# Squares of an RMS norm summed over eight blocks by GpSimd, with one TensorE matmul behind

**Trace summary.** The page is one execution under the profiler, slowest core; times in us unless marked ns, Lnnn a source line. Parts: engine busy times, 40 slices in busy tenths (PEclk is TensorE's granted clock), DMA queues, the critical chain, the costliest instruction groups (busy, mean ns, idle before and its releaser), DMA issues.

```text
span 3875.1 us, 51603 instructions; the slowest of 8 cores (3831.7 to 3875.1 us)
## 1 busy us (share of the span) xinstructions
PE 3318.5 (86%) x18184; PEld 1709.4 (44%) x18184; DVE 1438.3 (37%) x2518; ACT 1200.7 (31%) x2346; POOL 239.1 (6%) x190
## 2 busy tenths in 40 slices
PE   2429989887899999999998677675889999999998
PEld 1204545454554444444444343443555444444443
DVE  3513545454552212222213476543552222222222
ACT  1234545443441221111221343332443222232221
POOL 2030000000000000000000132230000000000000
PEclk9669999998999999999998788887999999999999
DMA  7761232358343111110115644448235101111101
GB/s 138 154 196 50 66 92 73 89 146 183 100 121 81 34 44 44 44 44 17 33 39 144 172 147 137 147 116 189 88 131 104 44 1 44 44 44 44 44 1 44
DMA packets 149143, 336.26 MB, mean 87 GB/s; under 512 B 66208, under 2 KB 82720, under 8 KB 141600
## 3 DMA queue, kind: packets, MB, share of 16 engines
q1 hardware_dynamic: 141120, 256.90, 20.8%
q0 software_dynamic: 7776, 76.06, 10.9%
HBM read 256.91 MB, written 115.87 MB: 96 GB/s over the span
## 4 chain that ended last, share of the span: by engine, by line
PE 67%; DMA 11%; DVE 8%; SPq 5%; ACT 4%; issue 3%; DVEq 0%; ACTq 0%; POOL 0%; POOLq 0%
PE ps L525 56%; PE ps L745 5%; SPq L269 4%; DMA xA<-scr_res 2%; PE ps L517 2%; DMA scr_m<-stg 2%; PE ps L672 2%; DMA scr_res<-xA 2%; ACT sq L877 1%; DMA mask<-c_mask 1%; ACT bsh L1015 1%; DMA xB<-scr_res 1%; DVE scr L1552 1%; PE ps L729 1%; DMA yb<-yev 1%
## 5 line engine op out<-in xcount | busy, mean ns | idle before, releaser
L525 PE MATMUL ps<-xn,wgu 128*128 128x512 bf16 x5632 | 1227.0, 379 | 4.0 <-ACT scr L1104 4.0
L525 PEld LDWEIGHTS ps<-xn,wgu 128*128 128x128 bf16 x5632 | 551.3, 98 | 669.5 <-issue 6.6
L1104 ACT ACTIVATE scr<-ps 128x512 f32<-128x512 f32 x352 | 210.0, 597 | 1309.2 <-PE ps L525 1308.5
L525 PE MATMUL ps<-hid,wdn 128*128 128x512 bf16 x2816 | 613.4, 380 | 0.0
L1498 DVE TENSOR_TENSOR hid<-scr,ps 128x512 bf16<-128x512 f32 x352 | 242.0, 688 | 979.0 <-PE ps L525 759.5
L525 PEld LDWEIGHTS ps<-hid,wdn 128*128 128x128 bf16 x2816 | 276.2, 98 | 333.7 <-issue 3.3
L517 PE MATMUL ps<-sq,ones_bf 128*128 128x512 bf16 x448 | 139.2, 397 | 150.6 <-ACT sq L877 135.6
L525 PE MATMUL ps<-xn,l_wi 128*128 128x512 bf16 x1024 | 244.5, 397 | 22.8 <-DVE xn L1187 12.4
L745 PE MATMUL ps<-cpt,cvw 128*128 128x256 bf16 x2048 | 255.7, 291 | 0.0
L745 PEld LDWEIGHTS ps<-cpt,cvw 128*128 128x128 bf16 x2048 | 213.5, 105 | 37.7 <-issue 0.5
L525 PE MATMUL ps<-cm,xn 128*128 128x512 bf16 x1024 | 229.3, 382 | 0.0
(11 more groups left out here) (253 smaller groups left out, 2852.9 us busy)
## 6 DMA issues: line engine op xcount, KB each, us to landing
xA<-scr_res SPq DMA_DIRECT2D x76, 512.0 KB, 6.6
xB<-scr_res SPq DMA_DIRECT2D x76, 512.0 KB, 6.6
scr_res<-xA SPq DMA_DIRECT2D x60, 512.0 KB, 4.4
scr_res<-xB SPq DMA_DIRECT2D x56, 512.0 KB, 4.3
scr_res<-xC SPq DMA_DIRECT2D x44, 512.0 KB, 3.9
wgu<-ffn_gu POOLq DMA_DIRECT2D x22, 1024.0 KB, 42.5
xC<-scr_res SPq DMA_DIRECT2D x40, 512.0 KB, 7.2
wdn<-ffn_dn POOLq DMA_DIRECT2D x8, 1408.0 KB, 31.5
```

The lines of the kernel that those rows point to most:

```text
L525: i = pe.matmul(pb, lhs(k), rhs(k), start=k == 0, stop=k == n - 1)
L1104: a.activation(self.scr[:, hc % 2, :], self.bank_of(("ga", li, u, hc)), AF.Silu).then_inc(A.up(("ev", "ga", li, u, hc)))
```

**Starting point.**

| | before |
|---|---|
| time, median of 3 runs | 3885.17 us (3883.37 to 4281.37) |
| the profiled execution's own time | 3876.68 us |
| its span on the slowest core | 3875.1 us |
| PE busy | 3318.5 us, 86%, 18184 matmuls |
| DVE busy | 1438.3 us, 37% |
| ACT busy | 1200.7 us, 31% |
| POOL busy | 239.1 us, 6%, 190 instructions |
| chain that ended last | PE 67%, DMA 11%, DVE 8% |
| line 525 on that chain (the grouped matmuls) | 56% |
| line 517 on that chain (sums of squares) | 2% |

**Reference program.**

```python
D_MODEL = 1024
SEQ = 4096
FFN_HIDDEN = -(-8 * D_MODEL // (3 * 256)) * 256     # 2816
...
def rmsnorm(x, g):
    xf = x.astype(jnp.float32)
    y = xf * lax.rsqrt(jnp.mean(xf * xf, axis=-1, keepdims=True) + EPS)
    return (y * g.astype(jnp.float32)).astype(x.dtype)
...
def swiglu(xn, wg, wu, wd):
    return (jax.nn.silu(xn @ wg) * (xn @ wu)) @ wd
...
    for i in range(DEPTH):                          # DEPTH = 2
        ...                                         # mixer of the layer, x = x + mix
        x = x + cross_attention(rmsnorm(x, ca_norm[i]), ...)
        x = x + swiglu(rmsnorm(x, ffn_norm[i]), ffn_w_gate[i], ffn_w_up[i], ffn_w_down[i])
    return rmsnorm(x, final_norm)
```

**Change tried.** In 23 norms (those of F0 and F1 for tiles 1 to 7, of L1's tile 0, and the 8 final norms) GpSimd adds the eight squared blocks in fp32, into the tile of `rstd`; the last addition writes bf16 into the fourth tile of the ring, and one matmul against ones sums the partitions. ScalarE's squares come two to a block `hc` and wait for GpSimd's additions where they waited for TensorE's sums. The places of the sum and of `rstd` in the order of each engine move to later blocks.

```diff
@@ -32,6 +32,8 @@
     if _u + 1 < NT:
         NORMS.append(("F1", _u + 1))
 BEFORE = {k: (NORMS[n - 1] if n else None) for n, k in enumerate(NORMS)}
+
+PRE = [(ps, i) for ps in ("F0", "F1") for i in range(1, NT)] + [("L1", 0)] + [("FN", i) for i in range(NT)]
 GAIN = {"L0": G_E, "C0": G_CA, "F0": G_FFN, "L1": G_O, "C1": G_CA + 8, "F1": G_FFN + 8, "FN": G_FIN}
 PASS_BEFORE = {"C0": "L0", "F0": "C0", "L1": "F0", "C1": "L1", "F1": "C1"}
 
@@ -447,6 +449,8 @@
         g.wait_ge(P.s, P["cv1", 0, NT - 1, 7])
         for k in range(4):
             self.load_dn(g, 0, k)
+        for u in range(NT):
+            self.pool_presum(g, ("F0", u + 1) if u + 1 < NT else ("L1", 0))
         L = self.l1_in
         T_ = self.tab_out
         g.wait_ge(P.s, P["up", 0, NT - 1, HC - 1])
@@ -485,6 +489,12 @@
         g.wait_ge(P.s, P["cv1", 1, NT - 1, 7])
         for k in range(4):
             self.load_dn(g, 1, k)
+        for u in range(NT):
+            if u > 0:
+                self.pool_presum(g, ("FN", u - 1))
+            if u + 1 < NT:
+                self.pool_presum(g, ("F1", u + 1))
+        self.pool_presum(g, ("FN", NT - 1))
 
     def load_gu(self, g, li, k):
         g.dma_start(out=self.ffn[li][0][:, 2 * k:2 * k + 2], in_=self.d["ffn_gu"][li][:, 2 * k:2 * k + 2]).then_inc(self.gu_in[k].up(li, 16), 16)
@@ -515,6 +525,25 @@
         for dc in dcs:
             pe.wait_ge(A.s, A[("sq",) + key + (dc,)])
             pe.matmul(pb, self.ones_bf[:], self.sq[:, dc % 4, :], start=dc == 0, stop=dc == 7).then_inc(P.up(("sqr",) + key + (dc,)))
+
+    def pe_presum(self, pe, key):
+
+        pe.wait_ge(self.G.s, self.G[("pre",) + key + (7,)])
+        pb = self.open(pe, ("rms",) + key, "a")
+        pe.matmul(pb, self.ones_bf[:], self.sq[:, 3, :], start=True, stop=True).then_inc(self.P.up(("sqr",) + key + (7,)))
+
+    def pool_presum(self, g, key):
+
+        V, A, G = self.V, self.A, self.G
+        b = BEFORE[key]
+        acc = self.rstd[:]
+        g.wait_ge(V.s, V[("fin", b[1], 7) if b[0] == "FN" else ("xn",) + b + (7,)])
+        for dc in range(1, 8):
+            g.wait_ge(A.s, A[("sq",) + key + (dc,)])
+            if dc > 1:
+                g.wait_ge(G.s, G[("pre",) + key + (dc - 1,)])
+            o = self.sq[:, 3, :] if dc == 7 else acc
+            g.tensor_tensor(o, self.sq[:, 0, :] if dc == 1 else acc, self.sq[:, dc % 4, :], ALU.add).then_inc(G.up(("pre",) + key + (dc,)))
 
     def group(self, pe, key, readers, lhs, rhs, n, among=ALL, first=None):
 
@@ -559,7 +588,7 @@
             self.pe_gate_up(pe, 1, u, ("F1", u + 1) if u + 1 < NT else None)
             for dc in range(8):
                 self.pe_down(pe, 1, u, dc)
-        self.pe_sums(pe, ("FN", NT - 1), range(8))
+        self.pe_presum(pe, ("FN", NT - 1))
 
     def pe_setup(self, pe):
         P, V, A, G = self.P, self.V, self.A, self.G
@@ -749,17 +778,17 @@
     def pe_gate_up(self, pe, li, u, nxt):
         ps = "F%d" % li
         wgu = self.ffn[li][0]
-        n0, n1 = (12, 14) if li == 0 else (16, 18)
+        at = 14 if li == 0 else 19
         for hc in range(HC):
             if u == 0 and hc % 2 == 0:
                 pe.wait_ge(self.gu_in[hc // 2].s, self.gu_in[hc // 2][li])
             for k, nm, rd in ((0, "ga", "a"), (1, "up", "v")):
                 first = self.xn_ready(pe, (ps, u)) if (hc, k) == (0, 0) else None
                 self.group(pe, (nm, li, u, hc), rd, lambda dc: wgu[:, hc, k, dc, :], lambda dc: self.xn[:, dc, :], 8, first=first)
-            if li == 1 and u > 0 and hc in (4, 6):
-                self.pe_sums(pe, ("FN", u - 1), range(0, 4) if hc == 4 else range(4, 8))
-            if nxt is not None and hc in (n0, n1):
-                self.pe_sums(pe, nxt, range(0, 4) if hc == n0 else range(4, 8))
+            if li == 1 and u > 0 and hc == 6:
+                self.pe_presum(pe, ("FN", u - 1))
+            if nxt is not None and hc == at:
+                self.pe_presum(pe, nxt)
 
     def pe_down(self, pe, li, u, dc, among=ALL):
         V = self.V
@@ -871,10 +900,17 @@
             elif dc % 2 == 0:
                 a.wait_ge(self.xin[s][dc // 2].s, self.xin[s][dc // 2][key])
             if dc >= 4:
-                a.wait_ge(P.s, P[("sqr",) + key + (dc - 4,)])
+                self.wait_square(a, key, dc - 4)
             elif b is not None:
-                a.wait_ge(P.s, P[("sqr",) + b + (dc + 4,)])
+                self.wait_square(a, b, dc + 4)
             a.activation(self.sq[:, dc % 4, :], self.x[s][:, dc, :], AF.Square).then_inc(A.up(("sq",) + key + (dc,)))
+
+    def wait_square(self, a, key, dc):
+
+        if key in PRE and dc < 7:
+            a.wait_ge(self.G.s, self.G[("pre",) + key + (max(dc, 1),)])
+        else:
+            a.wait_ge(self.P.s, self.P[("sqr",) + key + (dc,)])
 
     def act_rstd(self, a, key):
 
@@ -1096,7 +1132,7 @@
 
     def act_gate(self, a, li, u, nxt):
         P, V, A = self.P, self.V, self.A
-        s0 = 6 if li == 0 else 12
+        s0 = 6 if li == 0 else 13
         for hc in range(HC):
             a.wait_ge(P.s, P["ga", li, u, hc])
             if hc >= 2:
@@ -1104,17 +1140,13 @@
             a.activation(self.scr[:, hc % 2, :], self.bank_of(("ga", li, u, hc)), AF.Silu).then_inc(A.up(("ev", "ga", li, u, hc)))
             if li == 1 and u > 0:
                 if hc < 4:
-                    self.act_squares(a, ("FN", u - 1), range(hc, hc + 1))
-                elif hc == 5:
-                    self.act_squares(a, ("FN", u - 1), range(4, 8))
-                elif hc == 6:
+                    self.act_squares(a, ("FN", u - 1), range(2 * hc, 2 * hc + 2))
+                elif hc == 7:
                     self.act_rstd(a, ("FN", u - 1))
             if nxt is not None:
                 if s0 <= hc < s0 + 4:
-                    self.act_squares(a, nxt, range(hc - s0, hc - s0 + 1))
-                elif hc == (13 if li == 0 else 17):
-                    self.act_squares(a, nxt, range(4, 8))
-                elif hc == (14 if li == 0 else 18):
+                    self.act_squares(a, nxt, range(2 * (hc - s0), 2 * (hc - s0) + 2))
+                elif hc == (15 if li == 0 else 20):
                     self.act_rstd(a, nxt)
 
 
```

**Effect.** New time over old: 0.9885, so faster.

The changed kernel takes 0.9885 of the time before, 95% interval [0.9854, 0.9915]. Of the median before, 3885.24 us, that makes 3840.6 us: 44.6 us less, with 33 to 57 inside the interval. It is under 2%, and just inside the predicted range of 3840 to 3870 us. The ratio leaves out executions in which one die (four of the eight cores) ran at a lower clock than the other, so it rests on two of the six executions after, 3841.9 and 3834.88 us.

A forecast was written before the change was run, and what follows sets the result against it. The prediction took TensorE to bound the kernel in the feed-forward passes. From 3885 us it took 33 for removed matmul slots and added 1 at the end: 3853 us, range 3840 to 3870.

The forecast's parts named there:

- The slots saved in full: Feed-forward passes: 7 of 8 sum matmuls leave TensorE in 22 norms, 0.217 us each, saving 33.4 us in full.
- GpSimd's addition at 1.96 us: GpSimd's sums: an addition takes 1964 ns, a chain of seven 13.7 us; tightest in the second layer, about 5 us spare.
- The end of the kernel, 1 us more: Kernel's end: squares no longer wait for TensorE's sums, but one 2 us addition precedes the matmul; 1 us more.
- The way to a slower kernel, additions of 4 us each: Norms: VectorE's work slows GpSimd's additions to some 4 us, chain 28 us; TensorE held 118 us, about 3970; slower 0.03.

**Why the prediction was right, and where its terms were off.**

The main cause of the measured outcome is the 7 of 8 sum matmuls that left TensorE's queue. TensorE is busy without a gap in the feed-forward passes, but for the first tile of the first one, so each matmul that leaves gives back its slot of 0.216 us. With eight matmuls per sum put back, and all else of the change left in, the kernel took 1.001 [0.998, 1.0041] of the time before; the change alone had 0.9885 [0.9854, 0.9915].

- **The slots saved in full (33.4 us forecast for 22 norms).** Right for 21 of them: the second feed-forward pass fell by 21.2 us (14 x 7 x 0.216), tiles 1 to 7 of the first by 10.6 (7 x 7 x 0.216). The prediction had asked that nothing new make TensorE wait, and showed it for one tile of the second pass alone. In the first tile of the first pass it did not hold: that tile should have lost 1.5 us and got 3.4 us longer in the mean of the cores (81.5 to 84.9). There the squares of the next tile wait for a late x at the head of ScalarE's queue and hold up the SiLUs that free PSUM; TensorE's waits for them grew from 2.8 us to 6.0 in the mean. With eight matmuls per sum put back the tile was 4.3 us longer than before, and with its squares three blocks later (and the sum and the root two) it was 76.1 us in place of 84.9. The two passes together gave 28.4 us.
- **GpSimd's addition at 1.96 us.** Mis-sized: it took 1.15 to 1.16 us. The row it came from is of another pass, where such additions are slower beside VectorE's work (last section). So the chain of seven ended 8 us ahead of its matmul and not 5. The error had no effect on the time: with 13 operations in place of 7 the second pass was as long, 914.3 to 914.5 us on six of eight cores.
- **The end of the kernel, 1 us more.** Right, in part by luck: it cost 0.9 us on the core compared, 15.6 against 14.7 us behind the start of the last down matmul. The addition that now stands there took 1.15 us and not 2; gaps ahead of it and behind it (0.21 and 0.26 us) and a later last square, which had not been counted, made up for most of that.
- **The way to a slower kernel, additions of 4 us each.** A late chain does hold TensorE, but the condition did not occur: an addition took 1.15 to 1.16 us, beside VectorE's products and without. With 25 operations in place of 7, a chain of 32.5 us, TensorE waited 12.2 us at each of 14 sums of the second pass, and the kernel took 4115.77 us. The price named, some 118 us for a chain of 28, counted the waits alone; of the 201.6 us by which the second pass grew with 25 operations, 31.1 came from the lower clock after each wait.

The passes and the end give 27 us (28.4 less about 1), the mean of the 8 cores' spans fell by 26.5 (3855.0 to 3828.6), and the forecast was 32, under 1%. The time by the ratio fell by 44.6, or 1.15%: more than forecast, and 0.6 us inside the end of the range of 3840 to 3870 us. That it still fell inside owes something to luck. Of the rest, some 18 us, half lies in how far the slowest core of the two profiles stood above the mean: 20 us before (3875.1), 11 after (3839.7). Stretches that the change doesn't touch scatter by more than that: between the two passes the same kernel took 872 to 882 us by core in one profile and 879 to 903 in another. The other half lies in the choice of executions: the one profiled before, 3876.68 us, is 8.6 under the median. Whether all of it is scatter is not settled. A second measurement of the same kernel speaks for it: 3858.06 and 3856.79 us, where the kernel before had a mean of 3877.7 on the same chip, so 20 us.

**What to carry to other kernels.**

Where one engine is busy without a gap at full clock, count the slots that a change takes out of its queue and ask of each where the replacement chain must be done: up to that point the helper's work is free (13 operations for 7 made no wait in the second pass), past it each microsecond is paid, and the clock besides (waits of 170.5 us made that pass 201.6 us longer). Check that at every place where the change acts, the first tile of a pass above all, where loads are late. An operation that waits for a load, put ahead of others in an in-order queue, holds up all that stands behind it.

**What the runs showed of the hardware.**

GpSimd's price for one shape depended on what VectorE did beside it. All GpSimd operations of the two lines below in the kernel after (core 2; ns min/median/max; times of first and last start):

```profile
L546 POOL TENSOR_TENSOR rstd<-rstd,sq x115: 1152/1156/1160, 1192.1 to 3821.5; 128x512 f32<-128x512 f32 x115
...
L482 POOL TENSOR_TENSOR xC<-xC,scr x64: 1254/2113/3115, 2168.5 to 2585.4; 128x512 f32<-128x512 f32 x64
```

The second line ran between the feed-forward passes, often beside VectorE's work with two inputs in SBUF, as here (same kernel and core):

```profile
2397.22 1.22 DVE L1631 TENSOR_TENSOR t<-t,rot 128x1024 f32<-128x1024 f32 x1
...
2399.28 1.34 DVE L1633 TENSOR_TENSOR xs<-t,t 128x1008 bf16<-128x1008 f32 x1
...
2397.45 4.30 POOL L482 TENSOR_TENSOR xC<-xC,scr 128x512 f32<-128x512 f32 x2 [2.46 <-DVE scr L1584]
```

Two of the same line without such company, the first with VectorE idle, the second beside a product with one operand in PSUM:

```profile
2188.46 1.27 POOL L482 TENSOR_TENSOR xC<-xC,scr 128x512 f32<-128x512 f32 x1 [1.12 <-DVE scr L1584]
...
2580.25 1.27 POOL L482 TENSOR_TENSOR xC<-xC,scr 128x512 f32<-128x512 f32 x1 [0.46 <-DVE scr L1584]
...
2581.14 0.69 DVE L1584 TENSOR_TENSOR scr<-ps,scr 128x512 f32<-128x512 f32 x1 [1.03 <-ACT scr L1197]
```

Of the 512 additions of that line on all 8 cores, 176 overlapped no instruction of VectorE with two inputs in SBUF, and these took 1252 to 1277 ns. The other 336 overlapped such instructions for over 0.8 us each and took 2107 to 3117 ns. So within one line, one shape and one type the price went with what VectorE did beside it, without exception; no run here takes VectorE's instructions away. The type of the operands doesn't explain it: the additions of the change, one operand in bf16, took some 110 ns less than the undisturbed ones in fp32.

The additions of the change ran beside VectorE's products, of which one operand is in PSUM, or beside nothing of VectorE, and none on this core took over 1160 ns. The Trainium skill, "GPSIMD Engine Reference", gives about 2.6 cycles per element for a two-input operation (section "Elementwise — side-by-side cycle accounting"). By that and the 1.2 GHz it reckons with there, 512 elements are an estimated 1.11 us; the trace agrees with 1.15 to 1.16. The Trainium skill, same page, section "Specifications", says that its SBUF interfaces are shared with VectorE, with contention from VectorE's instructions with two SBUF inputs. The trace agrees: 2107 ns and more beside such instructions, 1277 and less without.
